# Channel sums of a convolution pre-added on VectorE, a top-k taken off the residual stores, and one weight chunk fewer stored as bf16

### What does this kernel compute?

```python
def reference(x, ...):
    h = layer_norm(x, emb_ln_g, emb_ln_b)
    proj = h @ w_in                       # latents cq (384), ckv (256), kr (32), conv input (2 x 512)
    attn_out = mla_attention(...)         # 8 heads: 64 columns and 32 rotary columns; kr shared by all heads
    conv_out = conformer_conv(...)        # a * sigmoid(g) -> depthwise conv, width 31 -> layer_norm over 512 channels -> silu
    mix = concat([attn_out, conv_out]) @ w_o
    h = layer_norm(ALPHA * h + mix, ln1_g, ln1_b)
    affinity = softmax(h @ w_router)      # 16 experts
    gates, idx = top_k(affinity.T, 256)   # each expert picks 256 of 2048 tokens
    y = gates * ((silu(xg @ w_gate) * (xg @ w_up)) @ w_down)   # 1024 -> 2048 -> 1024, per expert
    return layer_norm(ALPHA * h + scatter_add(y, idx), ln2_g, ln2_b)
```

### What was edited?

- For three of the four token groups of the convolution, VectorE adds the four channel groups (values and squares) and TensorE sums each result once: 2 statistics matmul calls for such a group in place of 8. The last group keeps the old form.
- `wlr`, the repeated rotary weights, is made by VectorE during s1, in the place of the start of s2. TensorE enters s2 after the last square of s1 and may make two latent blocks before the rest of s1 is over.
- The last token group's product with the reciprocal deviation moves from POOL to VectorE, and so does the zeroing of rows of qT: two parts at the head and two at the end of VectorE's s2.
- The top-k opens when the affinities are there; the experts, and POOL's and SP's part of s6, wait for the stores of the residual rows. The buffers of the top-k no longer share memory with those rows.
- Chunk 8 isn't stored as bf16 any more: 22 are. In s5 loads and casts are issued after other rows.

```diff
-PRE = [c for c in range(8, E * NCH) if c % 5 in (1, 3)]
-NC0, NC2, NC3 = 8, 11, 18
+PRE = [c for c in range(11, E * NCH) if c % 5 in (1, 3)]
+NC0, NC2, NC3 = 8, 10, 17
...
+    wlr = ar.alloc("wlr", [128, 8, 2, 128], BF16, top=True)
+    ysum = [ar.alloc("ysum", [128, 512], F32) for _ in range(2)]
+    qsum = [ar.alloc("qsum", [128, 512], F32) for _ in range(2)]
...
+        def stats(b):
+            s1 = 4 + (b % 2) * 2
+            e.wait_ge(dve_cs, 6 * b + 6)
+            if b >= 2:
+                e.wait_ge(dve_nb, 3 * (b - 1))
+            e.matmul(bank(s1), lhsT=onesf[:], rhs=ysum[b % 2][:], start=True, stop=True)
+            e.matmul(bank(s1 + 1), lhsT=onesf[:], rhs=qsum[b % 2][:], start=True, stop=True).then_inc(pe_stat, 1)
+
         for i in range(17):
...
-            if i >= 1:
+            if i in (5, 9, 13):
+                stats(i // 4 - 1)
+            if i >= 13:
                 j = i - 1
-                b, m = divmod(j, 4)
+                m = j % 4
                 e.wait_ge(act_ysq, j + 1)
-                if m == 0 and b >= 2:
-                    e.wait_ge(dve_nb, 3 * (b - 1))
-                s1 = 4 + (b % 2) * 2
-                e.matmul(bank(s1), lhsT=onesf[:], rhs=yc[b % 2][:, m, :], start=(m == 0), stop=(m == 3))
-                e.matmul(bank(s1 + 1), lhsT=onesf[:], rhs=ysq[j % 2][:], start=(m == 0), stop=(m == 3)).then_inc(pe_stat, 1)
+                if m == 0:
+                    e.wait_ge(dve_nb, 3 * 2)
+                e.matmul(bank(6), lhsT=onesf[:], rhs=yc[1][:, m, :], start=(m == 0), stop=(m == 3))
+                e.matmul(bank(7), lhsT=onesf[:], rhs=ysq[j % 2][:], start=(m == 0), stop=(m == 3)).then_inc(pe_stat, 1)
 
...
+        e.wait_ge(ld_wl, 16)
+        e.tensor_copy(out=wlr[:, :, 0, :].rearrange("p k (q c) -> p k q c", c=32), in_=wl[:, :, 640:672].unsqueeze(2).to_broadcast([128, 8, 4, 32])).then_inc(dve_wl, 1)
+        e.tensor_scalar(out=wlr[:, :, 1, :].rearrange("p k (q c) -> p k q c", c=32)[:, :, :, 0:16], in0=wl[:, :, 656:672].unsqueeze(2).to_broadcast([128, 8, 4, 16]), scalar1=-1.0, scalar2=None, op0=ALU.mult).then_inc(dve_wl, 1)
+        e.tensor_copy(out=wlr[:, :, 1, :].rearrange("p k (q c) -> p k q c", c=32)[:, :, :, 16:32], in_=wl[:, :, 640:656].unsqueeze(2).to_broadcast([128, 8, 4, 16])).then_inc(dve_wl, 1)
+
+        def add(b, m):
+            pb = b % 2
+            e.wait_ge(act_ysq, 4 * b + m + 1)
+            if m == 1:
+                if b >= 2:
+                    e.wait_ge(pe_stat, b - 1)
+                e.tensor_tensor(out=ysum[pb][:], in0=yc[pb][:, 0, :], in1=yc[pb][:, 1, :], op=ALU.add).then_inc(dve_cs, 1)
+                e.tensor_tensor(out=qsum[pb][:], in0=ysq[0][:], in1=ysq[1][:], op=ALU.add).then_inc(dve_cs, 1)
+            else:
+                e.wait_ge(dve_cs, 6 * b + 2 * m - 2)
+                e.tensor_tensor(out=ysum[pb][:], in0=ysum[pb][:], in1=yc[pb][:, m, :], op=ALU.add).then_inc(dve_cs, 1)
+                e.tensor_tensor(out=qsum[pb][:], in0=qsum[pb][:], in1=ysq[m % 2][:], op=ALU.add).then_inc(dve_cs, 1)
+
+        def moments(b):
             s1 = 4 + (b % 2) * 2
             pb = b % 2
-            e.wait_ge(pe_stat, 4 * b + 4)
+            e.wait_ge(pe_stat, b + 1 if b < 3 else 7)
...
+        def normed(m):
+            e.wait_ge(act_crs, 4)
+            e.wait_ge(dve_sub, 12 + m + 1)
+            e.tensor_tensor(out=ctmp[m % 2][:], in0=ctmp[m % 2][:], in1=crstd[1][:], op=ALU.mult).then_inc(dve_cm, 1)
+
+        for m in range(1, 4):
+            add(0, m)
+        for b in range(3):
+            if b < 2:
+                add(b + 1, 1)
+            moments(b)
+            center(b, 0)
+            center(b, 1)
+            center(b, 2)
+            center(b, 3)
+            if b < 2:
+                add(b + 1, 2)
+                add(b + 1, 3)
+        moments(3)
+        center(3, 0)
+        center(3, 1)
+        normed(0)
+        normed(1)
+        center(3, 2)
+        normed(2)
+        center(3, 3)
+        normed(3)
+
+    end_s1 = [(act_silu, 16), (pe_stat, 7), (dve_sub, 16), (pool_cm, 12), (dve_cm, 4), (dve_wp, 25)]
+    latents_ready = [(act_ysq, 16), (pe_stat, 7), (dve_nb, 12), (dve_wp, 25), (dve_wl, 3)]
...
-        for h0, q in ((0, 3), (2, 2), (1, 1), (3, 0)):
-            e.memset(qT[q * 32:(q + 1) * 32, h0::4, :], 0.0).then_inc(pool_qz, 1)
         cast_chunks(e, NC0, NC2)
-        e.wait_ge(pool_qz, 4)
         e.memset(vaug[:, :, :, 64:65], 1.0).then_inc(pool_v1, 1)
 
     def pe_s2(e):
-        gate(e, end_s1)
+        e.wait_ge(act_ysq, 16)
         e.wait_ge(dve_wl, 3)
 
...
+                if b == 0:
+                    gate(e, latents_ready)
...
     def dve_s2(e):
         gate(e, end_s1)
-        e.wait_ge(ld_wl, 16)
-        e.tensor_copy(out=wlr[:, :, 0, :].rearrange("p k (q c) -> p k q c", c=32), in_=wl[:, :, 640:672].unsqueeze(2).to_broadcast([128, 8, 4, 32])).then_inc(dve_wl, 1)
-        e.tensor_scalar(out=wlr[:, :, 1, :].rearrange("p k (q c) -> p k q c", c=32)[:, :, :, 0:16], in0=wl[:, :, 656:672].unsqueeze(2).to_broadcast([128, 8, 4, 16]), scalar1=-1.0, scalar2=None, op0=ALU.mult).then_inc(dve_wl, 1)
-        e.tensor_copy(out=wlr[:, :, 1, :].rearrange("p k (q c) -> p k q c", c=32)[:, :, :, 16:32], in_=wl[:, :, 640:656].unsqueeze(2).to_broadcast([128, 8, 4, 16])).then_inc(dve_wl, 1)
+        def zero_rows(h0, q):
+            e.memset(qT[q * 32:(q + 1) * 32, h0::4, :], 0.0).then_inc(dve_qz, 1)
+
+        zero_rows(0, 3)
+        zero_rows(2, 2)
 
...
+        zero_rows(1, 1)
+        zero_rows(3, 0)
...
-            if t == 1:
+            if t == 2:
                 cast_chunks(e, NC3 + 1, NC3 + 2)
             if t == 5:
+                cast_chunks(e, NC3 + 2, NC3 + 3)
+            if t == 7:
                 e.wait_ge(st_ma, 16 * 4)
                 load_up(e, 1)
-            if t == 7:
+            if t == 9:
                 e.wait_ge(st_mb, 16 * 2)
                 load_down(e, 1)
-                cast_chunks(e, NC3 + 2, NC3 + 3)
-            if t == 9:
                 e.wait_ge(pe_at, 8)
                 load_down(e, 2)
-            if t == 11:
+            if t == 10:
                 cast_chunks(e, NC3 + 3, NC3 + 4)
-            if t == 12:
+            if t == 14:
                 e.wait_ge(st_mc, 16 * 4)
                 load_up(e, 2)
 
...
-    end_s5 = [(dve_aff, NT), (act_se, NT), (pe_lb, NT), (pool_r, 2 * NT), (st_ma, 16 * 4), (st_mb, 16 * 2), (st_mc, 16 * 4), (st_macc, 16 * 6)]
-    ar.release(rsA, nmA, *attnT, convT, wo, wr, wrg, g0, g1, b1, bcol, bhl, o32, xs[6], *xs[11:], *h1T, *lgT, *smx, *nmx, *ssum, *srec, *sex)
+    end_s5 = [(dve_aff, NT), (act_se, NT), (pe_lb, NT)]
+    rows_stored = [(pool_r, 2 * NT), (st_ma, 16 * 4), (st_mb, 16 * 2), (st_mc, 16 * 4), (st_macc, 16 * 6)]
...
+    A8 = ar.alloc("A8", [128, 256], F32, top=True)
+    junk = [ar.alloc("junk", [128, 256], F32, top=True) for _ in range(3)]
...
+    ar.release(g1, b1, xs[6], *xs[11:])
...
     def sp_s6(e):
         gate(e, end_s5)
+        gate(e, rows_stored)
         e.wait_ge(precast, 32 * len(PRE))
 
     def pool_s6(e):
         gate(e, end_s5)
+        gate(e, rows_stored)
         for c in range(3, NWB):
             load_chunk(e, c)
         cast_chunks(e, NC3 + 4, len(PRE))
...
-    end_s6 = [(dve_tk, n_tk1 + 8)]
+    end_s6 = [(dve_tk, n_tk1 + 8)] + rows_stored
```

More of the change, by code:

```diff
@@ L488, in build @@
     pe_stat = sem("pe_stat")
+    dve_cs = sem("dve_convsum")
+    dve_wl = sem("dve_wl")
     dve_nb = sem("dve_cvar")
@@ L493, in build @@
     pool_cm = sem("pool_cmul")
+    dve_cm = sem("dve_cmul")
     act_silu = sem("act_convT")
@@ L497, in pool_s1 @@
         gate(e, end_s0)
-        for n in range(16):
+        for n in range(12):
             b, m = divmod(n, 4)
@@ L537, in act_s1 @@
                 e.activation(out=yc[b % 2][:, m, :], in_=bank(i % 2), func=AF.Identity, bias=cb[:, m:m + 1], scale=1.0)
-                if i >= 2:
-                    e.wait_ge(pe_stat, i - 1)
+                if 2 <= i < 14:
+                    jb, jm = divmod(i - 2, 4)
+                    e.wait_ge(dve_cs, 6 * jb + (2, 2, 4, 6)[jm])
+                elif i >= 14:
+                    e.wait_ge(pe_stat, 3 + i - 13)
                 e.activation(out=ysq[i % 2][:], in_=bank(i % 2), func=AF.Square, bias=cb[:, m:m + 1], scale=1.0).then_inc(act_ysq, 1)
@@ L548, in act_s1 @@
                     n = 4 * b + m
-                    e.wait_ge(pool_cm, n + 1)
+                    if b < 3:
+                        e.wait_ge(pool_cm, n + 1)
+                    else:
+                        e.wait_ge(dve_cm, m + 1)
                     e.activation(out=convT[:, m, b * 512:(b + 1) * 512], in_=ctmp[m % 2][:], func=AF.Silu, bias=clb[:, m:m + 1], scale=clg[:, m:m + 1]).then_inc(act_silu, 1)
@@ L574, in dve_s1 @@
             e.tensor_scalar(out=Wv[:, k, :, :], in0=src[:, :, 64:128], scalar1=sc, scalar2=None, op0=ALU.mult).then_inc(dve_wp, 1)
-        for b in range(4):
+        e.wait_ge(ld_wl, 16)
```

(47 more changed lines are left out.)

### What does the profiler show before the change?

How to read it: one execution, slowest core, us unless ns; L and a number is a source line. 1 busy time by engine, 2 the same in 40 slices (tenths; PEclk the granted TensorE clock), 3 DMA queues, 4 the chain that set the end, 5 groups by cost and what they waited for, 6 DMA issues and landing times.

```text
span 2050.6 us, 32666 instructions; the slowest of 8 cores (2023.7 to 2050.6 us)
## 1 busy us (share of the span) xinstructions
PE 1584.5 (77%) x12506; PEld 1060.8 (52%) x12506; DVE 599.5 (29%) x1462; ACT 708.8 (35%) x1051; POOL 260.5 (13%) x266
## 2 busy tenths in 40 slices
PE   3999858788778895019999699788969979879950
PEld 1444323354444453017777477666757657657730
DVE  6531157413222663061111111111102201111118
ACT  3513346799886553002222022211212112112216
POOL 0101240201000454300100011010110101001000
PEclk8999979999998998559999899999989989989985
DMA  8799999999997999894999999999999999999947
GB/s 191 161 111 111 110 109 112 114 177 155 111 109 128 142 167 151 145 149 78 192 204 228 197 189 207 227 182 209 203 197 213 198 206 200 204 213 181 226 96 293
DMA packets 46248, 348.31 MB, mean 170 GB/s; under 512 B 7136, under 2 KB 8544, under 8 KB 27504
## 3 DMA queue, kind: packets, MB, share of 16 engines
q0 software_dynamic: 27760, 242.64, 79.6%
q1 hardware_dynamic: 18336, 103.58, 15.6%
HBM read 517.44 MB, written 105.91 MB: 304 GB/s over the span
## 4 chain that ended last, share of the span: by engine, by line
PE 57%; ACT 12%; DMA 8%; DVE 7%; issue 7%; another core or an unknown queue 5%; POOL 3%; DVEq 0%; ACTq 0%; SPq 0%; POOLq 0%
PE ps L1479 11%; PE ps L1481 10%; PE ps L1460 10%; PE ps L1496 10%; ACT ptb L992 8%; DMA moe_acc<-xs 5%; PE ps L516 5%; DMA moe_acc<-yg,idxi 3%; PE ps L457 1%; PE ps L956 1%; PE ps L459 1%; POOL xs L1120 1%; POOL xs L1118 1%; PE ps L657 1%
## 5 line engine op out<-in xcount | busy, mean ns | idle before, releaser
L1564 DVE TENSOR_TENSOR actT<-ps,sa 128x256 bf16<-128x256 f32 x256 | 108.7, 424 | 852.4 <-ACT sa L1524 836.0
L1479 PE MATMUL ps<-xgT,wgu 128*128 128x256 bf16 x2048 | 272.2, 277 | 100.8 <-DMA wgu<-w_gu 83.8
L1524 ACT ACTIVATE sa<-ps 128x256 f32<-128x256 f32 x256 | 98.3, 384 | 659.9 <-PE ps L1481 659.9
L1479 PEld LDWEIGHTS ps<-xgT,wgu 128*128 128x128 bf16 x2048 | 201.5, 99 | 179.4 <-issue 113.4
L1496 PE MATMUL ps<-wdb,actT 128*128 128x512 bf16 x1024 | 265.0, 385 | 13.8 <-DMA wdb<-w_down 13.8
L1481 PE MATMUL ps<-xgT,wgu 128*128 128x256 bf16 x2048 | 271.3, 276 | 0.0
L992 ACT ACTIVATE ptb<-ps 128x1536 bf16<-128x1536 f32 x171 | 231.7, 1497 | 28.4 <-PE ps L956 27.9
L1460 PE MATMUL ps<-Pm,h1b 128*128 128x256 bf16 x2048 | 229.0, 275 | 0.0
L1481 PEld LDWEIGHTS ps<-xgT,wgu 128*128 128x128 bf16 x2048 | 203.2, 99 | 26.2
L1460 PEld LDWEIGHTS ps<-Pm,h1b 128*128 128x128 bf16 x2048 | 201.8, 99 | 27.7
L956 PE MATMUL ps<-qT,kT 128*128 128x512 bf16 x512 | 145.2, 393 | 37.4 <-ACT ptb L992 27.6
(11 more groups left out here) (228 smaller groups left out, 1516.1 us busy)
## 6 DMA issues: line engine op xcount, KB each, us to landing
wgu<-w_gu POOLq DMA_DIRECT2D x41, 2048.0 KB, 55.4
w_gu_bf<-w_gu POOLq DMA_DIRECT2D x23, 2048.0 KB, 90.1
wgu<-w_gu_bf SPq DMA_DIRECT2D x23, 2048.0 KB, 22.4
wdb<-w_down POOLq DMA_DIRECT2D x41, 1024.0 KB, 63.2
w_down_bf<-w_down POOLq DMA_DIRECT2D x23, 1024.0 KB, 102.5
wdb<-w_down_bf SPq DMA_DIRECT2D x23, 1024.0 KB, 32.8
xt<-x SPq DMA_DIRECT2D x16, 512.0 KB, 8.1
xs<-x POOLq DMA_DIRECT2D x16, 512.0 KB, 44.2
```

What stands on the lines that cost most here:

```text
L1479: e.matmul(gb[:, 0:CAP], lhsT=wgu[s][:, 0, k, j * 128:(j + 1) * 128], rhs=xgT[:, k, :], start=(k == 0), stop=(k == 7))
L1524: e.activation(out=sa[ft % 2][:], in_=bank(4 + ft % 2)[:, 0:CAP], func=AF.Silu).then_inc(act_sa, 1)
L1564: e.tensor_tensor(out=actT[n % 4][:], in0=bank(4 + ft % 2)[:, CAP:2 * CAP], in1=sa[ft % 2][:], op=ALU.mult).then_inc(dve_at, 1)
```

### How fast was the old version?

| | |
|---|---|
| time, median of 3 | 2053.23 us (2051.32 to 2057.56) |
| profiled execution: its time, its span | 2051.69 us, 2050.6 us |
| span of the cores | 2023.7 to 2050.6 us |
| busy: PE, ACT, DVE, POOL | 77%, 35%, 29%, 13% |
| DMA queue q0 (Pool's, with casts) | 242.64 MB, 79.6% of 16 engines' time |
| DMA queue q1 (SP's and others) | 103.58 MB, 15.6% |
| PE idle in the experts, released by a weight load | 83.8 us at L1479, 13.8 us at L1496 |
| f32 statistics, for one block (L525, L526) | 4 PE instructions, two of each line |
| zeroing 32 rows of qT on POOL (L643) | 4 x 3566 ns |

### Faster or slower?

New time over old: 0.9853, so faster.

The changed kernel takes 2023.59 us (median, 2022.41 to 2025.6) against 2055.39 us for the kernel before beside it; the ratio is 0.9853, 95% interval 0.9831 to 0.9874, or 30 us less (26 to 35). The chip has a slower state, which one of the four runs behind 2055.39 us was in (2152.11 us); the other three have a median of 2053.23 us, and every ratio here is of runs in the faster state. The slowest core's profiled span went from 2050.6 to 2023.0 us.

What follows compares the result with a forecast made beforehand. TensorE and its waits were to set the order up to the top-k, DMA engines in the experts. Idle DMA time filled, 27 + 6 us, and 9 us of transfers saved made 42 us less: 2011 us, range 1988 to 2036.

Steps and rivals of the forecast that it cites:

- the prediction's sum: Over the whole kernel: 27 and 6 us of idle DMA time filled plus 9 us of transfers saved, 42 us less.
- The prediction's term for it: Experts' opening: DMA share 0.55 over 61 us from 914 us on, so 27 us idle that an earlier opening fills.
- The rest of the earlier opening: Experts: opening near 840 us instead of 914, of which some 35 us turn into waits for weights.
- TensorE's gain ahead of attention: Convolution and latents: about 28 us gained by the start of attention.
- The convolution's part: Convolution: 36 of 64 statistics instructions go, 9 x 1.71 = 15 us of TensorE time.
- the wait behind it: Convolution's end, TensorE waiting 252 to 277 us: 10.7 us less from wlr, some 5 from VectorE products and early latents.
- The zeroings of qT's rows: Either end of VectorE's part before attention: the two zeroings may take 2 to 5 us of the gain back.
- The chunk taken from the stored ones: DMA queues: one stored chunk fewer saves a 20 us cast and 9 us read, adds a 20 us direct load: 9 us less.
- The 6: Around 850 us, before the experts: some 6 us of idle DMA time to be filled.
- The strongest way to a slower time: Before the experts: stores and casts fill the queue until the old opening, extra load costs 11 us: 2064 us; slower 0.06.

### Why was the prediction right, and where its sum was not?

The prediction was 2011 us, 42 less than before, in a range of 1988 to 2036; measured were 2023.59 us, 30 us less by the ratio (26 to 35). The direction and the main mechanism held. Below, idle DMA time is the length of a stretch times one less the DMA share, a mean over the cores, and busy DMA time is the rest of the stretch; the prediction's sum was 27 and 6 us of idle time filled and 9 us of transfers saved.

**The main cause: the top-k no longer waits for the stores of the residual rows, so the experts open earlier and fill DMA time that lay idle.** The experts open 62 us earlier (847.8 for 910.1 us, medians of the cores) and end 29.5 us earlier. In the first 61 us after the opening the DMA share is 1.02 where it was 0.55, and over the whole of the experts the idle DMA time fell from 34.4 to 6.8 us. With this part alone put into the kernel before it took 22 us less (18 to 27); with this part alone taken out of the changed kernel, only 11 of the 30 us were left (7 to 16), and the share after the opening was 0.58 again. The prediction's term for it, 27 us of idle time, is what the traces show: 27.6 over the experts, and 27.8 as the mean of all cores in the first 61 us of them before. Timed by itself the part gave 22 us; in its trace idle time fell by 27 us too, but busy DMA time rose by some 13 for the same transfers (two traces taken at different times, which may differ by 5 us for that alone).

**The rest of the earlier opening turned into waits for weights, as forecast.** The prediction had the opening at 840 us for 914 and 35 of those us lost in waits. The opening came 62 us earlier and not 74, mainly because the last affinity came 16 us earlier where TensorE's gain had been put at 28. Of the 62 us 33 did not come out at the end. TensorE's waits for weights in the experts are 122.7 us where they were 97.6, and the granted clock there is 0.942 for 0.955. The DMA share over the experts is 0.97 before and 0.99 now.

**TensorE's gain ahead of attention was forecast at 28 us and measured 18.** The convolution's part was right: 15 us forecast, 16 measured. So was the wait behind it, which fell by 15.5 us (25.04 to 9.57) where 10.7 and 5 had been forecast. Two things took this back on the profiled core. The zeroings of qT's rows that VectorE took over had been put at 2 to 5 us and cost 8.4. Each takes 3.47 us (as on POOL, where it took 3.57 and nobody waited for it). The last two delay the first score matmul by 5.6 us (a wait of 6.98 us for one of 1.37); of the first two, VectorE comes out at 259.7 us although the squares it has to add are there at 257, 2.8 us. The prediction had no term for the other thing, TensorE's granted clock at the start of the latents. Of the 14 us from 238 to 252 TensorE was busy for 4.5 and waited for 9.57; the 44 matmuls from 261.3 us on ran at a granted clock of 0.78, a mean of the levels 1.2 and 2.4 GHz, and took 13.3 us, where the same 44 took 10.4 us at 1.00, 2.4 GHz, before. That is 2.9 us, and the 16 matmuls ahead of them, 5.93 us for 4.5 at the earlier pace (9.08 us for 32), add an estimated 1.4.

By the Trainium skill, page "VectorE: DVE Perf Modes", section "Zero memsets can be issued as uint32 (trn2)", a memset takes one cycle per element whatever the type, and a zero memset can be issued over 4-byte elements. The trace has 4096 bf16 elements in 3472 ns, 0.85 ns each, and no other type, so it shows neither half; no run here has the 4-byte form.

**Those 18 us are worth nothing that can be told alone, and the prediction did not see why.** With only the parts ahead of attention in it, the kernel ran 3 us faster (between 8 faster and 2 slower). Attention ended 20 us earlier, and the last affinity came 3 us later. The Pool queue was still full of casts when attention ended, the last five tiles of the input x, which the output projection adds, were queued behind them, and VectorE waited 22 us for them on average (38.4 us on one core). Here a stage that reached a loaded queue earlier just waited for it.

**The chunk taken from the stored ones was forecast as 9 us by DMA busy time; alone it cost 9 us.** With 22 stored chunks and the new order of casts and loads as the only change, the kernel took 2064 us by its ratio of 1.0043 (6 to 12 us more). Busy DMA time fell by 8 us, as forecast; but the DMA engines then lay idle for 34.6 us in the latents and attention (9.7 before), and the experts, which open where they did, have a direct load more. The step that failed is counting saved transfers as saved time, though the queue they leave has holes.

**Together these two parts are worth 11 us, though alone they are worth 3 and -9.** With both in (and the top-k behind the stores) the kernel was 11 us faster (7 to 16), and no core waited for tiles of x. The reading that fits is that the shorter queue lets TensorE's 18 us through. That kernel also has the new places of loads and casts in the output projection; their share was not measured apart, but with these places and 23 stored chunks in the changed kernel seven of eight cores waited for x again, 6.3 to 25.8 us.

**Where the missing 12 us went.** The sum had 33 us of idle DMA time filled (27 after the opening, 6 around 850 us) and 9 us less busy time. Measured up to the experts' end: idle time down by 17.7 us, busy time by 11.8. The 27 are there, and 3.2 us more from attention's end to the last affinity. The 6 are not: the stretch between the last affinity and the opening has 2.7 us more idle time than before. On the profiled core the share is 0.41 and 0.55 from 846 to 856 us, as POOL issues its next loads only at 851.6, when the last store has landed. And 10.4 us are new idle time, 4.3 before attention and 6.1 in it, where one cast fewer was queued. In the changed kernel the DMA share of core 6 in the last 18 us of attention is 0.02.

**Whether that new idle time is worth filling stays open.** One cast moved into it filled it. By its ratio this kernel took 10 us less than the changed kernel, with overlapping intervals, by the raw medians 2 us less, and in its trace the experts' last matmul came 3 us later. Two things stand against a gain: all 8 cores waited for the tiles of x again (14.4 us on average), and the same 327 MB up to the experts' end took 1902 us of DMA time for 1890. Why the same bytes take longer when the engines are idle less was not tried; that the cores, which all read the same HBM in the same phases, slow each other is only a guess.

The strongest way to a slower time was a queue that stays full until the old opening, 2064 us. It did not come about: on the profiled core the stores had landed at 851 us, 4 us before the top-k was done at 855.5.

### What carries over to other kernels?

Where transfers set the end, price a change by the DMA idle time that it fills, stage by stage, and not by the time that the compute chain gains: an opening 62 us earlier filled 28 us of idle time, and one 47 us earlier gave 19 to 22 us. Even filled time is not gained in full where busy time grows with it (12 of 37 us came back between two kernels measured side by side). Before counting on an engine's gain, look at what the next stage loads and what stands ahead of it in the same queue: 18 us vanished behind casts that were needed only much later. And two parts that act on the two sides of one queue couldn't be priced apart here: 3 faster and 9 slower made 11 faster.

### What did the runs show of the hardware that was not expected?

- VectorE was held up beside POOL in the first round of the top-k, which now runs beside POOL's last residual row. Timelines of the changed kernel, POOL first, then VectorE:

```profile
808.80 2.34 POOL L1190 TENSOR_TENSOR xs<-xs,b 128x1024 f32<-128x1024 f32 x1
...
809.41 1.75 DVE L1444 SCALAR_TENSOR_TENSOR thr<-nge,thr 128x1 f32<-128x1 f32 x1
...
813.89 0.16 DVE L1444 SCALAR_TENSOR_TENSOR thr<-nge,thr 128x1 f32<-128x1 f32 x1
```

  The same instruction on one element per partition takes 1.75 us beside POOL's row and 0.16 us alone, and it ends with it (811.16 and 811.14 us). The Trainium skill, page "SBUF — State Buffer", section "Who interferes with whom", says that VectorE's second port pair is shared with GpSimd under an exclusive lock, and that a VectorE instruction with two SBUF inputs contends with a GpSimd instruction that reads SBUF; the trace agrees (both operands of this one, `nge` and `thr`, are in SBUF). It cost the top-k 1.6 us, and a cast that ended with POOL's row before it took 0.97 us for 0.17, 0.8 us more. POOL's row took 2.34 us, as without a neighbour.
- The time of the DMA engines for given bytes is not fixed: 327 MB per core took 1890 us of busy time in the changed kernel and 1902 us with one cast moved. The kernel with the top-k put back behind the stores, measured beside the latter, moved as much and took 1890 us too, with 76 us of idle time for 39. So of the 37 us of idle time between those two 12 came back as busy time. No run shows the cause.
